# Seventeen one-column activations ahead of ScalarE's function switches, and one half of a norm taken before the first silu

## Chip, cores and metric

One Trainium2 chip, eight NeuronCores, each running the same program on its own 1024 tokens; the weights are the same for all. The metric is device time in microseconds of the slowest core, as the median of several runs.

## What is computed

One inference step of a two-layer backbone. Each layer is half-step SwiGLU, token mixer, half-step SwiGLU; the mixer of layer 0 is a recurrent block (RG-LRU), that of layer 1 grouped-query attention. Each of these six sub-layers reads a normalised, modulated copy of the residual stream:

```
def rmsnorm(x, g):
    y = xf * lax.rsqrt(jnp.mean(xf * xf, axis=-1, keepdims=True) + EPS)
    return (y * g)
def sub_in(x, g, m, sidx):
    return rmsnorm(x, g[sidx]) * (1 + scale) + shift
def swiglu(h, w_gu, w_down):
    gt, up = jnp.split(h @ w_gu, 2, axis=-1)
    return (jax.nn.silu(gt) * up) @ w_down
# recurrent block, per direction: r, i = sigmoid(gates)
    a = jnp.exp(LRU_C * r * log_sigmoid(lam))
    u = jnp.sqrt(1 - a * a) * (i * xc);  h = scan(a, u)
    y = (hf + hb) * jax.nn.gelu(yb)
```

Width 1024, hidden width 2816; the final output is one more norm.

## The kernel before, in words

The residual stream lies in SBUF transposed, as eight tiles (dc) of 128 channels by 1024 tokens, and the tokens are worked on in two halves (tt) of 512. Each engine has its own program, written out by hand in the order of the work, and they meet at semaphores only; an engine runs strictly in its own order. Weights come in units of 512 to 704 KB through thirteen SBUF slots: POOL's queue issues their transfers in a planned order, each once TensorE is done with the slot's last holder, and SP's queue carries inputs, constants and outputs.

**A norm** of sub-layer s (`act_norm`) is, on ScalarE: eight squares of the first half (`act_sq`, L1082), one or two of the second, then for the first half `act_rstd` (Ln at L1089, Exp at L1092, since rsqrt(v) = exp(-0.5 ln v)), eight applies (`act_apply`, L1100, scale and shift into the bf16 tile `hT`), then the second half's remaining squares and its `act_rstd`. TensorE sums the squares over channels by a matmul with ones (`pe_sumsq`, L546); VectorE multiplies by rstd ahead of each apply (`dve_xn`, L1447) through two buffers, so at most two applies run ahead. The applies of the second half stand in the next sub-layer's own program.

**A SwiGLU block** (`pe_ffn`, `act_ffn`, `dve_ffn`; blocks f = 0 to 3) has 44 steps of 16 matmuls (L571): gate and up tiles of one hidden chunk for one half, each into a PSUM bank. Five steps of the first half come first, then five of the second half, then the halves alternate; so the sixth step is the first that needs the second half's `hT`. Of each step ScalarE takes the silu (L1166), which frees the gate bank, and VectorE the product (L1562), which frees the up bank; eight banks hold four steps. Then come 2 x 8 down projections (L606), whose results VectorE adds to the residual stream (L1464), and beside them the next norm. In block 1 (the second), the second half's `act_rstd` isn't part of the norm ahead of it: six of that half's square sums run on TensorE after the first step, and ScalarE takes first silu, then `act_rstd`, then goes on; the applies stand one step later there (`k0 = 1`).

**The recurrent stage** (`pe_lru`, `act_lru`, `dve_lru`) goes through eight channel chunks dc. ScalarE's order for one chunk: where dc is odd, two Gelus (L1189); the convolution's own tap of the next chunk (`conv_own`, L1197), which waits for TensorE and for a VectorE product two chunks back (L1622); four Tanhs for the gates (L1216), each freeing a pair of banks; two Exps (L1220), a square (L1223), a square root (L1225). VectorE does the rest of the convolution, the scans and products; TensorE the input projections (L701), gates (L714) and some modulation vectors (L505), whose weights are streamed in between.

**Tables.** ScalarE evaluates functions from a table that holds a set of them. Square, Identity and Copy need no load of their own anywhere in this trace, and Ln and Exp share a load; Silu, Sqrt, Gelu and, after a root, Tanh have loads ahead of them. The kernel doesn't write loads: they are inserted right ahead of the activation that needs another set, behind that activation's waits.

In the down projections of block 2, TensorE also begins attention's projections (`pe_front`), and in those of block 3 it turns the first half of the final output for storing (`pe_y`).

Of the kernel before, what the change touches and what calls it, by code (L numbers as in the profile page):

```python
# [6 lines left out]
F32 = mybir.dt.float32  # L7
BF16 = mybir.dt.bfloat16
ALU = mybir.AluOpType
AF = mybir.ActivationFunctionType  # L10
# [3 lines left out]
DC = 8  # L14
# [57 lines left out]
def build_program():  # L72
    nc = bass.Bass("TRN2", target_bir_lowering=False)
    PE, ACT, DVE, POOL, SP = nc.tensor, nc.scalar, nc.vector, nc.gpsimd, nc.sync
# [41 lines left out]
    with stack:  # L116
# [8 lines left out]
        def sb(name, shape, dt, on=None):  # L125
            return (on or stack).enter_context(nc.sbuf_tensor("s_" + name, shape, dt))
# [94 lines left out]
        qh = sb("qh", [128, 1], F32)  # L221
# [16 lines left out]
        ssqq = [sb(f"ssqq{k}", [128, NH], F32) for k in range(2)]  # L238
        rc = sb("rc", [128, 8], F32)
        rtok = sb("rtok", [128, 4], F32)  # L240
        sq = [sb(f"sq{i}", [128, H], BF16) for i in range(4)]
        rstd = sb("rstd", [128, T], F32)
        with contextlib.ExitStack() as es:
# [92 lines left out]
        def half(tt):  # L336
            return slice(tt * H, (tt + 1) * H)
# [183 lines left out]
        def wait_square_used(eng, s, i):  # L521

            tt, dc = divmod(i, DC)
            if added(s, tt) and dc < N_ADDED:
                eng.wait_ge(sq_added[s], (N_ADDED - 1) * tt + max(dc, 1))
            else:
                eng.wait_ge(sq_summed[s], by_pe(s, tt, dc))
# [541 lines left out]
            return ps[b], full[b], n + 1  # L1069


        def act_sq(s, tt, dc):
            i = tt * DC + dc
            if s == 0:
                ACT.wait_ge(x_lo if dc < 4 else x_hi, 4 * (tt + 1))
            else:
                ACT.wait_ge(x_new[s - 1], i + 1)
            if i >= 4:
                wait_square_used(ACT, s, i - 4)
            elif s > 0:  # L1080
                wait_square_used(ACT, s - 1, 15)
            ACT.activation(out=sq[i % 4][:], in_=xT[:, dc, half(tt)], func=AF.Square).then_inc(squared[s], 1)  # L1082

        def act_rstd(s, tt):
            p, _, _ = whole(("ss", s, tt))
            wait_square_used(ACT, s, 8 * tt + 7)
            if s > 0:
                ACT.wait_ge(xn_at[s - 1], 16)
            ACT.activation(out=rstd[:, half(tt)], in_=p[:], func=AF.Ln, bias=eps_sb[:, 0:1],  # L1089
                           scale=1.0 / D).then_inc(rstd_at[s], 1)  # L1090
            ACT.wait_ge(rstd_at[s], 2 * tt + 1)
            ACT.activation(out=rstd[:, half(tt)], in_=rstd[:, half(tt)], func=AF.Exp,  # L1092
                           scale=-0.5).then_inc(rstd_at[s], 1)
# [16 lines left out]
        def act_norm(s, lead, whole_norm=True):  # L1110


            for dc in range(DC):
                act_sq(s, 0, dc)
            for dc in range(lead):
                act_sq(s, 1, dc)
            act_rstd(s, 0)
            if s < N_FIN:
                for dc in range(DC):
                    act_apply(s, 0, dc)  # L1120
            for dc in range(lead, DC):
                act_sq(s, 1, dc)
                if s == N_FIN and 2 <= dc < 6:
                    act_y(dc - 2)
                if s == N_FIN and dc == 4:
                    act_raw(0)
                    act_raw(1)
                if s == N_ATT:
                    act_front(dc)
            if whole_norm:  # L1130
                act_rstd(s, 1)
# [23 lines left out]

        def act_ffn(f):
            s = N_FFN[f]
            k0 = 1 if f == 1 else 0
            for k in range(2 * FC):
                for dc in [range(4), range(4, 6), range(6, 8)][k - k0] if k0 <= k < k0 + 3 else ():  # L1160
                    act_apply(s, 1, dc)
                p, s_full, n = whole(("gu", f, k, 0))
                ACT.wait_ge(s_full, n)
                if k >= 4:
                    ACT.wait_ge(prod_at[f], k - 3)
                ACT.activation(out=sg[k % 4][:], in_=p[:], func=AF.Silu).then_inc(silu_at[f], 1)  # L1166
                if k0 == 1 and k == 0:
                    act_rstd(s, 1)
                if f == 2 and k == 38:
                    ACT.wait_ge(nb_at, 15)  # L1170
                    ACT.activation(out=nbias[:], in_=bm1[:, 3:4], func=AF.Sqrt).then_inc(nb_root, 1)
            act_norm(s + 1, 1, f < 3)

        def act_lru():
            s = N_LRU
            for dc in range(DC):
                act_apply(s, 1, dc)

            def pair(key):

                b, n = banks.at[key]
                return ps_s[b // 2], full[b], n + 1

            def gelu(dc):
                p, s_full, n = pair(("gy", dc))
                ACT.wait_ge(s_full, n)
                if dc >= 4:
                    ACT.wait_ge(y_at, 2 * (dc - 3))
                ACT.activation(out=gy[dc % 4][:], in_=p[:], func=AF.Gelu_apprx_tanh).then_inc(gy_at, 1)  # L1189

            def conv_own(dc):

                p, s_full, n = pair(("x", dc))
                ACT.wait_ge(s_full, n)
                if dc >= 2:
                    ACT.wait_ge(lru_at, LRU_STEP * (dc - 2) + 1)
                ACT.activation(out=xc[dc % 2][:], in_=p[:], func=AF.Identity, bias=convb_sb[:, dc:dc + 1],  # L1197
                               scale=convw_sb[:, 1, dc:dc + 1]).then_inc(c0_at, 1)

            conv_own(0)  # L1200
            conv_own(1)
            for dc in range(DC):
                k = dc % 2

                for n_ in (dc - 1, dc) if dc % 2 == 1 else ():
                    gelu(n_)
                if 2 <= dc + 1 < DC:
                    conv_own(dc + 1)
                for d in range(2):
                    for gi in range(2):  # L1210
                        i = dc * 4 + d * 2 + gi
                        p, s_full, n = pair(("gate", i))
                        ACT.wait_ge(s_full, n)
                        if dc >= 2 and d == 0 and gi == 0:
                            ACT.wait_ge(y_at, 2 * (dc - 1))
                        ACT.activation(out=(ra if gi == 0 else iu)[k][:, d, :], in_=p[:], func=AF.Tanh,  # L1216
                                       bias=hgb[:, d * 2 + gi, dc:dc + 1], scale=0.5).then_inc(gate_at, 1)
                for d in range(2):
                    ACT.wait_ge(gate_at, dc * 4 + d * 2 + 1)
                    ACT.activation(out=ra[k][:, d, :], in_=ra[k][:, d, :], func=AF.Exp, bias=Lc[:, d, dc:dc + 1],  # L1220
                                   scale=Lc[:, d, dc:dc + 1]).then_inc(a_at, 1)
                ACT.wait_ge(a_at, dc * 2 + 2)
                ACT.activation(out=tm[k][:], in_=ra[k][:], func=AF.Square).then_inc(asq_at, 1)  # L1223
                ACT.wait_ge(asq_at, dc + 1)
                ACT.activation(out=tm[k][:], in_=tm[k][:], func=AF.Sqrt, bias=qh[:, 0:1],  # L1225
                               scale=-0.25).then_inc(root_at, 1)

            act_norm(s + 1, 2, False)

        def act_q(tc, hf):  # L1230
# [318 lines left out]

        def dve_ffn(f):  # L1550
            s = N_FFN[f]
            k0 = 1 if f == 1 else 0
            if k0 == 0:
                for dc in range(4):
                    dve_xn(s, 1, dc)
            if f == 1:
                DVE.wait_ge(st_outs, 16)
            for k, (j, tt) in enumerate(steps):
                p, s_full, n = whole(("gu", f, k, 1))
                DVE.wait_ge(s_full, n)  # L1560
                DVE.wait_ge(silu_at[f], k + 1)
                DVE.tensor_tensor(out=act[tt][:, j, :], in0=sg[k % 4][:], in1=p[:],  # L1562
                                  op=ALU.mult).then_inc(prod_at[f], 1)

                for dc in ([range(4)] * k0 + [range(4, 6), range(6, 8)])[k] if k < 2 + k0 else ():
                    dve_xn(s, 1, dc)
                for m in mods_after(f, k):
                    dve_mod(m)
                if f == 2 and k == 14:
                    dve_bound_cached()  # L1570
                if f == 2 and k == 20:
                    dve_bound_largest()
                if f == 2 and k == 30:
                    dve_bound_product()
            if f == 2:
                dve_bound_bias()
            dve_out(s, ("dn", f), 0.5, 1, f)
# [599 lines left out]
```

## Time and profile before

| | us |
|---|---|
| three runs, median (lowest to highest) | 1412.29 (1411.85 to 1413.34) |
| the profiled execution's own time | 1410.74 |
| its span on the slowest core | 1409.7 |
| spans of the eight cores | 1403.3 to 1409.7 |
| TensorE matmuls busy (share of the span) | 1284.9 (91%) |
| VectorE busy | 548.9 (39%) |
| ScalarE busy | 539.2 (38%) |
| GpSimd busy | 137.1 (10%) |

The span runs from the first to the last instruction of a core; the execution's own time is 1.04 us longer. Busy shares are means over stages with different limits, so a stage is read from its own timeline. Matmul ends are modelled and reach a little into the next start. A row's bracket gives the idle time just ahead of an instruction and what ended it.

### The profile page before, as it was taken

The page shows a single profiled execution, that of the slowest core. Times are in us where ns is not written, and L with a number is a line of the kernel's source. Part 1 is how long each engine was busy: PE and PEld are TensorE (multiplying, and loading weights), DVE is VectorE, ACT ScalarE, POOL GpSimd, SP SyncE. Part 2 cuts the span into 40 slices and gives each one's busy share as a digit, 9 for nine tenths or more (in the row PEclk, how much of TensorE's full clock was granted, in tenths as well). Part 3 has the DMA queues.
Part 4 walks back from the last instruction along what each step waited for, and adds up shares of the span by engine and source line. Part 5 has one row for each costly group of instructions (what it writes and reads, how often), then busy time and mean ns, then how long its engine had stood idle before and what let it go on. Part 6 is the DMA issues. An engine that isn't in the chain of part 4 may idle for free.

```text
span 1409.7 us, 21429 instructions; the slowest of 8 cores (1403.3 to 1409.7 us)
## 1 busy us (share of the span) xinstructions
PE 1284.9 (91%) x7696; PEld 639.2 (45%) x7696; DVE 548.9 (39%) x924; ACT 539.2 (38%) x713; POOL 137.1 (10%) x236
## 2 busy tenths in 40 slices
PE   3799999957767999999999999998899999999997
PEld 2344444423323444444444444455666644444443
DVE  2412222357998521122332222258655453121233
ACT  3711111349996631111341112144688754111112
POOL 2111100002322000000001111110000010000000
PEclk9799999977777999999999999999999999999998
DMA  8999871216999954551438999950300337463002
GB/s 190 169 171 165 137 124 16 38 30 72 122 139 147 172 101 82 105 93 21 75 55 140 165 150 147 170 96 16 61 2 2 61 62 117 78 107 57 1 16 105
DMA packets 41662, 133.14 MB, mean 94 GB/s; under 512 B 7704, under 2 KB 10960, under 8 KB 41432
## 3 DMA queue, kind: packets, MB, share of 16 engines
q0 software_dynamic: 33168, 119.81, 53.0%
q1 hardware_dynamic: 7664, 11.73, 2.5%
q8 instruction: 66, 1.08, 0.3%
q10 hardware_dynamic: 728, 0.23, 0.1%
q14 instruction: 36, 0.29, 0.1%
HBM read 245.22 MB, written 6.32 MB: 178 GB/s over the span
## 4 chain that ended last, share of the span: by engine, by line
PE 78%; ACT 8%; DVE 6%; issue 4%; DMA 2%; ACTq 1%; DVEq 0%; POOLq 0%
PE pss L571 40%; PE pss L606 20%; PE pss L959 3%; PE pss L701 3%; PE pss L817 3%; PE pss L984 2%; PE pss L915 2%; ACT s_hT L1100 2%; DMA s_unit<-mod_w 2%; DVE s_xn L1447 1%; PE pss L488 1%; PE pss L546 1%; PE pss L750 1%; ACT s_PT L1301 1%; PE pss L714 1%
## 5 line engine op out<-in xcount | busy, mean ns | idle before, releaser
L571 PE MATMUL pss<-s_hT,s_unit 128*128 128x512 bf16 x2816 | 615.4, 380 | 8.3 <-ACT s_hT L1100 5.6
L571 PEld LDWEIGHTS pss<-s_hT,s_unit 128*128 128x128 bf16 x2816 | 274.0, 98 | 337.5 <-issue 13.2
L606 PE MATMUL pss<-s_act,s_unit 128*128 128x512 bf16 x1408 | 308.9, 379 | 0.0
L1562 DVE TENSOR_TENSOR s_act<-s_sg,pss 128x512 bf16<-128x512 f32 x176 | 120.6, 688 | 466.5 <-PE pss L571 434.0
L1166 ACT ACTIVATE s_sg<-pss 128x512 f32<-128x512 f32 x176 | 104.3, 596 | 452.8 <-PE pss L571 452.7
L606 PEld LDWEIGHTS pss<-s_act,s_unit 128*128 128x128 bf16 x1408 | 137.2, 98 | 161.8
L1082 ACT ACTIVATE s_sq<-s_xT 128x512 bf16<-128x512 f32 x104 | 63.6, 626 | 277.7 <-DVE s_xT L1464 268.9
L1464 DVE SCALAR_TENSOR_TENSOR s_xT<-pss,s_coefg,s_xT 128x512 f32<-128x512 f32 x96 | 70.9, 749 | 209.4 <-PE pss L606 185.8
L1301 ACT ACTIVATE s_PT<-pss,s_maskb 128x1024 bf16<-128x1024 f32 x96 | 103.2, 1111 | 27.6 <-PE pss L959 26.2
L2021 POOL DMA_DIRECT2D s_unit<-ffn_w_gu x88 | 46.8, 539 | 518.8 <-PE pss L571 204.7
L701 PE MATMUL pss<-s_hT,s_unit 128*128 128x512 bf16 x256 | 66.5, 424 | 8.9 <-ACT s_hT L1100 7.4
L1100 ACT ACTIVATE s_hT<-s_xn,s_coef 128x512 bf16<-128x512 f32 x84 | 63.7, 806 | 26.1 <-DVE s_xn L1447 26.1
L1447 DVE TENSOR_TENSOR s_xn<-s_xT,s_rstd 128x512 f32<-128x512 f32 x84 | 56.2, 689 | 39.8 <-ACT s_rstd L1092 30.1
L984 PE MATMUL pss<-s_Vt,s_PT 128*128 128x129 bf16 x768 | 60.5, 222 | 0.7 <-DVE s_osc L1869 0.6
L2019 POOL DMA_DIRECT2D s_unit<-mod_w x72 | 38.7, 544 | 223.8 <-PE pss L701 77.4
L984 PEld LDWEIGHTS pss<-s_Vt,s_PT 128*128 128x128 bf16 x768 | 51.6, 99 | 18.4 <-issue 2.7
L714 PE MATMUL pss<-s_xcb,s_gw 128*128 128x512 bf16 x64 | 24.4, 496 | 36.3 <-ACT s_ra L1216 22.2
L817 PE MATMUL pss<-s_unit,s_hT 128*128 128x256 bf16 x384 | 46.0, 277 | 3.9 <-DVE s_hT L1851 2.3
L701 PEld LDWEIGHTS pss<-s_hT,s_unit 128*128 128x128 bf16 x256 | 27.3, 108 | 48.5 <-issue 25.9
L959 PE MATMUL pss<-s_qT,s_kT 128*128 128x512 bf16 x128 | 39.0, 389 | 6.4 <-ACT s_PT L1301 3.8
L817 PEld LDWEIGHTS pss<-s_unit,s_hT 128*128 128x128 bf16 x384 | 37.9, 99 | 13.1 <-issue 5.5
L750 PE MATMUL pss<-s_yT,s_unit 128*128 128x512 bf16 x128 | 33.2, 418 | 5.2 <-DVE s_yT L1644 2.6
(178 smaller groups left out, 852.8 us busy)
## 6 DMA issues: line engine op xcount, KB each, us to landing
s_unit<-ffn_w_gu POOLq DMA_DIRECT2D x88, 512.0 KB, 9.8
s_unit<-mod_w POOLq DMA_DIRECT2D x72, 512.0 KB, 12.0
s_unit<-ffn_w_down POOLq DMA_DIRECT2D x32, 704.0 KB, 8.1
s_xtok<-xin SPq DMA_DIRECT2D x8, 512.0 KB, 11.1
s_unit<-lru_w_in POOLq DMA_DIRECT2D x16, 256.0 KB, 6.7
s_unit<-att_w_qkv POOLq DMA_DIRECT2D x6, 512.0 KB, 16.1
s_unit<-lru_w_out POOLq DMA_DIRECT2D x4, 512.0 KB, 9.3
s_unit<-att_w_o POOLq DMA_DIRECT2D x4, 512.0 KB, 7.1
```

The source lines that it names most:

```text
L571: mm = PE.matmul(ps[b][:], sv[:, dc, g, :], hT[:, dc, half(tt)], start=(dc == 0), stop=(dc == DC - 1))
L606: mm = PE.matmul(ps[b][:], sv[:, fc, :], act[tt][:, fc, :], start=(fc == 0), stop=(fc == FC - 1))
L701: mm = PE.matmul(ps[b - 1 + tt][:], sv[:, d2, :], hT[:, d2, half(tt)], start=(d2 == 0), stop=(d2 == DC - 1))
L817: mm = PE.matmul(ps[b][:, h2 * 256:(h2 + 1) * 256], hT[:, dc, tc * 128:(tc + 1) * 128], sv[:, dc, :], start=(dc == 0), stop=(dc == DC - 1))
L959: mm = PE.matmul(ps[b0 + j][:], key, qT[:, g * 4 + j * 2:g * 4 + j * 2 + 2, sg_ * SEG:(sg_ + 1) * SEG], start=True, stop=True)
L984: mm = PE.matmul(po, PT[i % 3][:, a * 128:(a + 1) * 128], Vt[:, kc, g, 0:HD + 1], start=(kc == 0 and a % 3 == 0), stop=(kc == KC - 1 and a ...
L1100: ACT.activation(out=hT[:, dc, half(tt)], in_=xn[i % 2][:], func=AF.Identity, bias=coef[:, 1, dc:dc + 1], scale=coef[:, 0, dc:dc + 1]).the ...
L1166: ACT.activation(out=sg[k % 4][:], in_=p[:], func=AF.Silu).then_inc(silu_at[f], 1)
L1301: ACT.activation(out=PT[i % 3][:], in_=ps_s[i % 2][:], func=AF.Exp, bias=mb[:, col:col + 1], scale=SCALE).then_inc(p_at, 1)
L1447: DVE.tensor_tensor(out=xn[i % 2][:], in0=xT[:, dc, half(tt)], in1=rstd[:, half(tt)], op=ALU.mult).then_inc(xn_at[s], 1)
L1464: DVE.scalar_tensor_tensor(out=xT[:, do, half(tt)], in0=p[:], scalar=coefg[:, do:do + 1], in1=xT[:, do, half(tt)], op0=ALU.mult, op1=ALU.a ...
L1562: DVE.tensor_tensor(out=act[tt][:, j, :], in0=sg[k % 4][:], in1=p[:], op=ALU.mult).then_inc(prod_at[f], 1)
```

## The change

`act_load_set(func)` is one activation on a 128x1 column of a constant, into a column of a new 128x32 tile that nobody reads. It has no wait of its own. It is called 17 times: with Ln at the start of each `act_norm` (five), with Silu at the start of each SwiGLU block (four), with Tanh at the start of the recurrent stage, after the second half's applies, and after each root but the last with Gelu or Tanh, whichever the next chunk begins with (seven). In block 1 the second half's `act_rstd` is taken before the first silu, and the applies and VectorE's normalisations stand at the same steps as in the other blocks.

```
         rtok = sb("rtok", [128, 4], F32)
+        dummy = sb("dummy", [128, 32], F32)
...
+        dummies = itertools.count()
+
+        def act_load_set(func):
+
+            i = next(dummies)
+            ACT.activation(out=dummy[:, i:i + 1], in_=qh[:, 0:1], func=func)
...
         def act_norm(s, lead, whole_norm=True):
+            act_load_set(AF.Ln)
             for dc in range(DC):
                 act_sq(s, 0, dc)
...
         def act_ffn(f):
             s = N_FFN[f]
-            k0 = 1 if f == 1 else 0
+            if f == 1:
+                act_rstd(s, 1)
+            act_load_set(AF.Silu)
             for k in range(2 * FC):
-                for dc in [range(4), range(4, 6), range(6, 8)][k - k0] if k0 <= k < k0 + 3 else ():
+                for dc in [range(4), range(4, 6), range(6, 8)][k] if k < 3 else ():
                     act_apply(s, 1, dc)
...
                 ACT.activation(out=sg[k % 4][:], in_=p[:], func=AF.Silu).then_inc(silu_at[f], 1)
-                if k0 == 1 and k == 0:
-                    act_rstd(s, 1)
...
+            act_load_set(AF.Tanh)
             conv_own(0)
             conv_own(1)
...
                 ACT.activation(out=tm[k][:], in_=tm[k][:], func=AF.Sqrt, bias=qh[:, 0:1],
                                scale=-0.25).then_inc(root_at, 1)
+                if dc + 1 < DC:
+                    act_load_set(AF.Gelu_apprx_tanh if dc % 2 == 0 else AF.Tanh)
...
         def dve_ffn(f):
             s = N_FFN[f]
-            k0 = 1 if f == 1 else 0
-            if k0 == 0:
-                for dc in range(4):
-                    dve_xn(s, 1, dc)
+            for dc in range(4):
+                dve_xn(s, 1, dc)
...
-                for dc in ([range(4)] * k0 + [range(4, 6), range(6, 8)])[k] if k < 2 + k0 else ():
+                for dc in [range(4, 6), range(6, 8)][k] if k < 2 else ():
                     dve_xn(s, 1, dc)
```

## Rows read from the trace of the kernel before

**Rows 1.** The page's span, and its groups of the two SwiGLU matmuls.

```profile
span 1409.7 us, 21429 instructions; the slowest of 8 cores (1403.3 to 1409.7 us)
...
L571 PE MATMUL pss<-s_hT,s_unit 128*128 128x512 bf16 x2816 | 615.4, 380 | 8.3 <-ACT s_hT L1100 5.6
...
L606 PE MATMUL pss<-s_act,s_unit 128*128 128x512 bf16 x1408 | 308.9, 379 | 0.0
```

**Rows 2.** ScalarE's groups by form: busy us, mean ns of one, idle before.

```profile
L1089 ACT ACT_TABLE_LOAD x7 | 9.0, 1283 | 0.1
...
L1171 ACT ACTIVATE s_nbias<-s_bm 128x1 f32<-128x1 f32 x1 | 0.2, 204 | 0.0
```

**Rows 3.** ScalarE's timeline, entry of the recurrent stage: start, length, instruction, idle before.

```profile
311.41 1.28 ACT L1216 ACT_TABLE_LOAD   x1 [4.18 <-PE pss L714]
```

**Rows 4.** The same, three Tanh loads of the recurrent loop.

```profile
341.48 2.00 ACT L1225 ACTIVATE s_tm<-s_tm,s_qh 128x2048 f32<-128x2048 f32 x1
343.39 1.19 ACT L1197 ACTIVATE s_xc<-pss,s_cpack 128x1024 f32<-128x1024 f32 x1
344.59 1.28 ACT L1216 ACT_TABLE_LOAD   x1
...
378.16 1.20 ACT L1197 ACTIVATE s_xc<-pss,s_cpack 128x1024 f32<-128x1024 f32 x1 [0.88 <-DVE s_iu L1622]
...
412.40 1.20 ACT L1197 ACTIVATE s_xc<-pss,s_cpack 128x1024 f32<-128x1024 f32 x1 [0.69 <-DVE s_iu L1622]
```

**Rows 5.** Windows of the recurrent stage: PE, PEld, DVE, ACT, POOL busy; PEclk, DMA, GB/s.

```profile
360.00:380.00 20.00, 11.80 (x133) 5.82 (x130) 17.98 (x18) 17.64 (x15) 6.94 (x9) 0.85 0.86 127
```

**Rows 6.** The chain that ended last, in the recurrent stage: start, us, what.

```profile
362.27 11.39 DMA s_unit<-mod_w
```

**Rows 7.** ScalarE's timeline, recurrent stage's end and block 1's start.

```profile
468.23 0.63 ACT L1082 ACTIVATE s_sq<-s_xT 128x512 bf16<-128x512 f32 x1 [1.31 <-DVE s_xT L1464]
468.88 1.28 ACT L1089 ACT_TABLE_LOAD   x1
470.17 0.69 ACT L1089 ACTIVATE s_rstd<-pss,s_eps_sb 128x512 f32<-128x512 f32 x1
...
493.41 1.28 ACT L1166 ACT_TABLE_LOAD   x1
...
500.27 1.52 ACT L1100 ACTIVATE s_hT<-s_xn,s_coef 128x512 bf16<-128x512 f32 x2 [1.49 <-DVE s_xn L1447]
```

**Rows 8.** TensorE's timeline over block 1's first five steps.

```profile
479.44 3.61 PE L571 MATMUL pss<-s_hT,s_unit 128*128 128x512 bf16 x16 [1.21 <-ACT s_hT L1100]
...
484.14 0.90 PE L546 MATMUL pss<-s_sq,s_ones_b 128*128 128x512 bf16 x2 [0.22 <-ACT s_sq L1082]
484.89 13.97 PE L571 MATMUL pss<-s_hT,s_unit 128*128 128x512 bf16 x64
501.94 10.30 PE L571 MATMUL pss<-s_hT,s_unit 128*128 128x512 bf16 x47 [3.07 <-ACT s_hT L1100]
```

**Rows 9.** ScalarE's timeline, block 2's start.

```profile
718.43 0.63 ACT L1092 ACTIVATE s_rstd<-s_rstd 128x512 f32<-128x512 f32 x1
720.09 1.52 ACT L1100 ACTIVATE s_hT<-s_xn,s_coef 128x512 bf16<-128x512 f32 x2 [1.03 <-DVE s_xn L1447]
...
724.62 0.60 ACT L1166 ACTIVATE s_sg<-pss 128x512 f32<-128x512 f32 x1
...
730.19 1.52 ACT L1100 ACTIVATE s_hT<-s_xn,s_coef 128x512 bf16<-128x512 f32 x2 [1.49 <-DVE s_xn L1447]
```

**Rows 10.** TensorE's timeline, sixth step of blocks 2 and 3.

```profile
731.85 13.33 PE L571 MATMUL pss<-s_hT,s_unit 128*128 128x512 bf16 x61 [0.54 <-ACT s_hT L1100]
...
1178.05 12.25 PE L571 MATMUL pss<-s_hT,s_unit 128*128 128x512 bf16 x56 [0.82 <-ACT s_hT L1100]
```

**Rows 11.** TensorE's timeline, down projections of blocks 2 and 3.

```profile
933.92 3.65 PE L817 MATMUL pss<-s_unit,s_hT 128*128 128x256 bf16 x32 [1.53 <-ACT s_hT L1100]
...
1367.57 0.24 PE L640 MATMUL pss<-s_ones_b,s_sq 128*128 128x1 bf16 x4 [1.22 <-ACT s_sq L1082]
```

More of the change, by code:

```diff
@@ L1 @@
 import contextlib
+import itertools
 import numpy as np
```

## The prediction

> **What bounds the kernel now.** I read the page's head and its groups first. TensorE's matmul groups show where it waits: in the gate-and-up projections (L571) it idles 8.3 us, 5.6 of them for ScalarE's normalised activations `hT`, and in the down projections (L606) 0.0 [rows 1]. So in the four SwiGLU blocks, ScalarE counts only at the edges of a block. The page prices a table load at 1283 ns and a one-column activation at 204 ns [rows 2]. Then I read ScalarE's timeline at every load, to see whether the engine had idled just before it and who waited afterwards; then TensorE's timeline, where the idle time that names ScalarE says how much an earlier ScalarE can return. Last come the windows and the chain of waits in the recurrent stage, where no single engine is the bound.
>
> **Prices.** A square ends at 468.86 and the Ln behind its load can start at 470.17: 1.31 us [rows 7]. Without a load, neighbours overlap: the root ends at 343.48, the next activation starts at 343.39 [rows 4]. So a load off the chain is worth up to 1.31 + 0.09 = 1.40, and a placeholder costs 0.20 - 0.09, about 0.12. Matmul ends are modelled and run about 0.15 into the next start (484.14 + 0.90 = 485.04, next start 484.89) [rows 8], so a listed TensorE idle time is 0.15 too short.
>
> The Trainium skill (ScalarE: Activation LUTs, What ACT_TABLE_LOAD costs) adds a drain of about 1.38 us, 2.66 us for a switch. Here the whole step from square to Ln is 1.31, so I use the row; what the page's price would make of the sum stands with the rivals.
>
> **The change, part by part.**
>
> *Recurrent stage, entry.* The first Tanh's load comes 4.18 us after ScalarE fell idle, once the gate matmuls are there, and TensorE waits behind it for the banks [rows 3]. Moved ahead of the convolution it lies in idle time: 1.29 gained, the load and its gap.
>
> *Recurrent stage, loop.* Seven loads move ahead of the waits that follow a root. Of the three Tanh loads, the first (344.59) had no idle time ahead: the load only swaps with the convolution, and the placeholder and a lost overlap cost 0.16 [rows 4]. In the other two the convolution waited 0.88 and 0.69 for VectorE; the load now lies in that wait, less the placeholder's part: +0.74 and +0.5 [rows 4]. Of the four Gelu ones, three are followed by a wait for TensorE that takes up the 0.12, the last costs 0.12. Entry and loop come to 2.25. The stage is tight: in one 20 us window VectorE is 17.98 and ScalarE 17.64 us busy and DMA at 0.86 [rows 5], and the chain runs through a weight transfer of 11.39 us [rows 6]. That transfer is issued when TensorE frees a slot, so most of the shift should pass through it. Ends: 0, if transfers hold the old beat; 1.29 + 0.88 + 0.69 = 2.9, if placeholders are free. I take 2.0, near the worked value.
>
> *Norm ahead of the second SwiGLU block, first half.* The load at 468.88 goes into the idle time after the last root: up to 1.40. The row chain behind it ends at TensorE's wait of 1.21 [rows 8], so 1.21 + 0.15 = **1.36**. Ends 1.0 and 1.4.
>
> *Second SwiGLU block, start.* Now: load, first silu, load, Ln, Exp, four applies, load (493.41), second silu, until the last apply ends at 500.27 + 1.52 = 501.79 and TensorE, idle for 3.07, resumes at 501.94 [rows 7, 8]. Two loads vanish and the first silu no longer sits in front. The moved step is two activations; it issues no DMA and passes nothing on SP's or POOL's queue. New, without the shift just counted: TensorE's last square sum ends at about 485.0 [rows 8], Ln at 485.15 (0.69, a gap of 0.09, Exp of 0.63) [rows 7, 9], so Exp ends at 486.56, load to 487.85, placeholder, first apply 487.98. In the third block the first four applies start at 720.09, and its silu load comes as the fourth ends, 1.29 ahead of the silu at 724.62, hence 3.22 for the four; from that first silu to the end of the last apply (731.71) it is 7.09 [rows 9]. So: first silu at 491.1, last apply ends at 498.2. TensorE's 64 matmuls end at 498.86, really 498.7 [rows 8]: half a microsecond after the data. So the whole idle time goes, 3.07 + 0.15 = **3.22**. What is queued behind the added wait: on ScalarE all silus, on VectorE the first product behind four normalisations. TensorE wants the first silu's bank and product's bank for its fifth step, three steps of 3.45 (a quarter of 13.97 less 0.15) after 484.89, at 495.2; the silu takes 0.60 [rows 9], and even a product twice as long is done by 493. Ends: 2.2, if each step of the chain takes 10% longer, and 3.3.
>
> *Third and fourth blocks, start.* The silu load moves behind the Exp (ends 719.06), where 1.03 is idle until the first apply; load and placeholder end at 720.46, 0.37 later than that apply started, and the 1.40 at the silu goes: 1.0 gained on ScalarE [rows 9]. TensorE's waits are 0.54 and 0.82 [rows 10], so **0.69** and **0.97**. Next late is TensorE itself. Ends 0.4 and 0.7; 0.6 and 1.0.
>
> *Norm ahead of attention, and final norm.* In the down projections before these, TensorE runs attention's projections, or the output transposes, as soon as the first half is normalised, and waits 1.53 and 1.22 [rows 11]. The Ln load ahead of that goes into idle time: **1.40** (limited by the load) and 1.22 + 0.15 = **1.37**. Ends 1.0 and 1.5 each.
>
> *At nothing:* the Ln loads in the first two blocks' down projections, where TensorE has no wait at all [rows 1], and the first block's silu load, which lies under the first five matmul steps; without that cover each placeholder costs 0.12.
>
> **Sum:** 2.0 + 1.36 + 3.22 + 0.69 + 0.97 + 1.40 + 1.37 = 11.0 us. The profiled execution took 1410.74 us, its span 1409.7 [rows 1]; 1410.74 - 11.0 = 1399.7. The median of the three runs is 1.55 higher, so the forecast is 1412.29 - 11.0 = **1401.3**.
>
> **Rivals.**
>
> 1. *Transfers pace the recurrent stage.* For: DMA is the longest piece of the chain there [rows 6]. Against: they are issued by a TensorE that would be earlier. The 2.0 is lost: gain 9.0, 1403.3.
> 2. *The delayed first silu becomes the new wait in the second block.* If the four applies run so late that the first product misses 495.2, TensorE stalls at its fifth step instead of its sixth. For: the wait stands in front of everything. Against: over 2 us of slack. With half the 3.22 lost: gain 9.4, 1402.9.
> 3. *Placeholders bring loads instead of moving them (slower).* If the load chosen for a placeholder serves a set that the next real function isn't in, it loads again. Place: the recurrent loop, 8 placeholders there, ScalarE 17.64 of 20 us busy. Price 8 x 1.40 = 11.2, plus 0.12 each, 12.2; outside it the early loads save nothing, and of the second block's 3.22 the two vanished loads remain, some 2.6. Time 1412.29 + 12.2 - 2.6 = 1421.9. It decides from the second double load in that loop on, if nothing else is gained. Against: between Ln and Exp, and Tanh and Exp, no load stands now, so the choice serves both, and the placeholder asks for the same function. It is also the case in which the change doesn't do what it says.
> 4. *A switch costs more than the row, and a moved one returns more.* Mechanism: a drain hidden in the neighbours' rows. TensorE's waits cap all terms but entry (+1.38) and attention (+0.28): gain 12.7, 1399.6. That is the rule of the Trainium skill's page named above (2.66 us for a switch). Against: 1.31 from square to Ln [rows 7].
> 5. *Little is left:* VectorE, as busy as ScalarE, or another core sets the end: gain under 2.8, about 1411.
>
> **How the numbers follow.** Forecast as worked: 0.62. Rival 1: 0.18. Rival 2: 0.08. Rival 3: 0.03. Rival 4: 0.04. Rival 5: 0.05. The gains reach from 7.4 (rivals 1 and 2 together, 1404.9) to 13.9 (rival 4 with every term at its high end, 1398.4); with the scatter of the three runs, 0.4 below and 1.05 above their median, that is 1398 to 1406. A change of 0.2%, 2.8 us, is about what a measurement of this kernel can tell from none. Faster by more: 0.62 + 0.18 + 0.08 + 0.04 = 0.92; within it 0.05; slower 0.03.
>
> **What would show it.** Right: two loads fewer in all; no load between the Tanh's wait and the Tanh at the recurrent stage's entry; TensorE's idle time for `hT` in L571 down from 5.6 us to under 0.5; in the second block no idle time at the sixth step, with the first silu some 3 to 4 us later than its matmuls; the waits of 1.53 and 1.22 at 0.3 or less. Rival 1: weight transfers in the recurrent stage land at the old distances and its length is unchanged. Rival 2: TensorE waits for ScalarE's silu or VectorE's product at the fifth step. Rival 3: more loads than before. The prediction is wrong if these waits go and the time does not follow, that is, if a wait of the same length appears behind them, in the attention stage above all.

## The result and the profile after

The changed kernel took 1397.75 us in the median of five runs (1397.21 to 1398.64), the kernel before 1411.85 in the same comparison (1409.71 to 1413.34): a ratio of 0.9899 [0.9888, 0.991], 14.1 us less. The forecast was 11.0 less, 1401.3, with a range that ended at 1398: the direction was right, the size too small. Medians and ratios here and below leave out executions in which part of the chip ran at a lower granted clock throughout. The profiled execution took 1398.64 us, its span 1397.6. The code has moved down a little: L571 is now L573, L606 L608, L1089 L1098, L1100 L1109, L1166 L1178, L1216 L1227; the placeholder is L1079.

The page's span and its groups of the two SwiGLU matmuls, after:

```profile
span 1397.6 us, 21444 instructions; the slowest of 8 cores (1393.8 to 1397.6 us)
...
L573 PE MATMUL pss<-s_hT,s_unit 128*128 128x512 bf16 x2816 | 615.1, 380 | 2.4 <-DMA s_unit<-ffn_w_gu 2.4
...
L608 PE MATMUL pss<-s_act,s_unit 128*128 128x512 bf16 x1408 | 308.9, 379 | 0.0
```

Beside [rows 1] the 5.6 us of idle time for `hT` are gone; what is left in L573 waits for a weight. The page is that of core 5, the slowest after the change; the timelines below are of core 7, like the rows of before. ScalarE's groups by form (busy, mean ns of one, idle before):

```profile
L1079 ACT ACT_TABLE_LOAD x17 | 21.8, 1283 | 0.3
L1236 ACT ACT_TABLE_LOAD x8 | 10.3, 1283 | 0.6
L1231 ACT ACT_TABLE_LOAD x4 | 5.1, 1283 | 0.1
L1079 ACT ACTIVATE s_dummy<-s_qh 128x1 f32<-128x1 f32 x17 | 3.4, 203 | 0.2
```

Each of the 17 placeholders has one load ahead of it. With the 8 and 4 shown and five single ones that is 34 loads, 36 before. ScalarE's timeline on core 7, entry and one turn of the recurrent loop, then the second block's start (start, length, instruction, idle before):

```profile
298.94 1.28 ACT L1079 ACT_TABLE_LOAD   x1
300.23 0.20 ACT L1079 ACTIVATE s_dummy<-s_qh 128x1 f32<-128x1 f32 x1
...
311.28 1.11 ACT L1227 ACTIVATE s_ra<-pss,s_hgb 128x1024 f32<-128x1024 f32 x1 [4.18 <-PE pss L716]
...
374.45 1.28 ACT L1079 ACT_TABLE_LOAD   x1
375.75 0.20 ACT L1079 ACTIVATE s_dummy<-s_qh 128x1 f32<-128x1 f32 x1
376.16 1.21 ACT L1207 ACTIVATE s_xc<-pss,s_cpack 128x1024 f32<-128x1024 f32 x1 [0.20 <-DVE s_iu L1633]
...
463.42 0.67 ACT L1098 ACTIVATE s_rstd<-pss,s_eps_sb 128x512 f32<-128x512 f32 x1
...
479.25 0.63 ACT L1101 ACTIVATE s_rstd<-s_rstd 128x512 f32<-128x512 f32 x1
479.90 1.28 ACT L1079 ACT_TABLE_LOAD   x1
481.19 0.20 ACT L1079 ACTIVATE s_dummy<-s_qh 128x1 f32<-128x1 f32 x1
481.30 1.50 ACT L1109 ACTIVATE s_hT<-s_xn,s_coef 128x512 bf16<-128x512 f32 x2
...
484.41 0.58 ACT L1178 ACTIVATE s_sg<-pss 128x512 f32<-128x512 f32 x1
```

The Tanh at entry starts at the end of its wait; in [rows 3] a load stood there. In the loop the wait for VectorE is 0.20 where [rows 4] have 0.88, since the load lies in it. The Ln at 463.42 follows its square without a load between them [rows 7]; two sets, not four, are loaded around the second block's first silu. TensorE on core 7, at the starts of blocks 1, 2 and 3 and at the two waits of [rows 11]:

```profile
472.72 3.62 PE L573 MATMUL pss<-s_hT,s_unit 128*128 128x512 bf16 x16
...
477.42 0.90 PE L548 MATMUL pss<-s_sq,s_ones_b 128*128 128x512 bf16 x2 [0.22 <-ACT s_sq L1091]
478.17 22.01 PE L573 MATMUL pss<-s_hT,s_unit 128*128 128x512 bf16 x101
...
709.82 25.42 PE L573 MATMUL pss<-s_hT,s_unit 128*128 128x512 bf16 x117
...
921.90 3.65 PE L819 MATMUL pss<-s_unit,s_hT 128*128 128x256 bf16 x32
...
1154.69 20.67 PE L573 MATMUL pss<-s_hT,s_unit 128*128 128x512 bf16 x95
...
1354.70 0.24 PE L642 MATMUL pss<-s_ones_b,s_sq 128*128 128x1 bf16 x4
```

The brackets of 1.21 and 3.07 [rows 8], 0.54 and 0.82 [rows 10], 1.53 and 1.22 [rows 11] have no counterpart. Where else the time went down is told by the length of each stage. A stage is cut out by the starts of the matmuls at its two edges; the table gives means over the eight cores of the two profiled executions.

| stage (after less before) | forecast, us | measured, us |
|---|---|---|
| first gate matmul to end of last root | -2.0 | -2.2 (133.21 to 130.98) |
| from there to the start of the output projection's last group of matmuls | 0 | -1.0 (31.16 to 30.14) |
| into block 1 (norm, first half) | -1.36 | -1.37 |
| block 1, start to sixth step | -3.22 | -3.18 |
| block 1, behind the sixth step | 0 | -0.64 (0 on five cores, -1.7 on cores 0, 3, 6) |
| block 2 / block 3, start | -0.69 / -0.97 | -0.71 / -0.99 |
| ahead of attention / final norm | -1.40 / -1.37 | -1.42 / -1.40 |
| attention, none of it changed | 0 | +1.6 (187.06 to 188.70) |

Every edge of a SwiGLU block came within 0.05 us of its term. Two stages got shorter that the sum had at nothing. Attention's length is scatter: 186.5 to 188.7 in the means of the sixteen profiles of this study, 187.8 when the kernel before was profiled a second time and 188.0 for the changed one.

### The profile page after: what moved, and what is told of

It is laid out like the page before. It is cut to its first block, busy times and chain, and to the rows that moved or that the text cites. A ratio compares the mean times of both kernels' runs of the same rounds, so it can differ in the third digit from the quotient of the medians.

```text
span 1397.6 us, 21444 instructions; the slowest of 8 cores (1393.8 to 1397.6 us)
## 1 busy us (share of the span) xinstructions
PE 1280.5 (92%) x7696; PEld 638.0 (46%) x7696; DVE 548.5 (39%) x924; ACT 538.0 (38%) x728; POOL 136.6 (10%) x236
## 4 chain that ended last, share of the span: by engine, by line
PE 81%; ACT 6%; DVE 4%; DMA 4%; issue 3%; POOL 0%; SPq 0%; DVEq 0%; ACTq 0%; POOLq 0%
PE pss L573 44%; PE pss L608 22%; PE pss L961 3%; PE pss L819 3%; PE pss L986 2%; PE pss L917 2%; DMA s_unit<-ffn_w_gu 2%; PE pss L752 1%; PE pss L490 1%; PE pss L703 1%; DMA s_xtok<-xin 1%; DMA s_unit<-mod_w 1%; ACT s_ra L1231 1%; ACT s_ra L1227 1%; ACT s_PT L1314 1%
## 5 line engine op out<-in xcount | busy, mean ns | idle before, releaser
L573 PE MATMUL pss<-s_hT,s_unit 128*128 128x512 bf16 x2816 | 615.1, 380 | 2.4 <-DMA s_unit<-ffn_w_gu 2.4
L573 PEld LDWEIGHTS pss<-s_hT,s_unit 128*128 128x128 bf16 x2816 | 274.1, 98 | 330.9 <-issue 6.5
L608 PE MATMUL pss<-s_act,s_unit 128*128 128x512 bf16 x1408 | 308.9, 379 | 0.0
L1178 ACT ACTIVATE s_sg<-pss 128x512 f32<-128x512 f32 x176 | 104.2, 595 | 451.9 <-PE pss L573 449.7
L608 PEld LDWEIGHTS pss<-s_act,s_unit 128*128 128x128 bf16 x1408 | 137.1, 98 | 161.9
L1109 ACT ACTIVATE s_hT<-s_xn,s_coef 128x512 bf16<-128x512 f32 x84 | 64.0, 807 | 22.8 <-DVE s_xn L1460 22.5
L819 PEld LDWEIGHTS pss<-s_unit,s_hT 128*128 128x128 bf16 x384 | 38.0, 100 | 12.2 <-issue 4.0
```

Source lines behind the costliest of these rows:

```text
L573: mm = PE.matmul(ps[b][:], sv[:, dc, g, :], hT[:, dc, half(tt)], start=(dc == 0), stop=(dc == DC - 1))
L608: mm = PE.matmul(ps[b][:], sv[:, fc, :], act[tt][:, fc, :], start=(fc == 0), stop=(fc == FC - 1))
L819: mm = PE.matmul(ps[b][:, h2 * 256:(h2 + 1) * 256], hT[:, dc, tc * 128:(tc + 1) * 128], sv[:, dc, :], start=(dc == 0), stop=(dc == DC - 1))
L1109: ACT.activation(out=hT[:, dc, half(tt)], in_=xn[i % 2][:], func=AF.Identity, bias=coef[:, 1, dc:dc + 1], scale=coef[:, 0, dc:dc + 1]).the ...
```

## The experiments

Two theories of the missing 3 us. **A:** TensorE's granted clock fell to half behind two of its waits (called a fall from here on), and after the change seldom or never does. **B:** the recurrent stage returned more than its 2.0, because moved loads are worth more there than the rows say.

**Both kernels again.** `after_again` is the changed kernel, `before_again` the kernel before.

> The changed kernel a second time. Theory A (the steps as worked out, plus a faster TensorE in the recurrent stage): block edges give back 9.1 us on every core (1.37, 3.2, 0.7, 1.4, 1.0, 1.4), ScalarE's chain through the recurrent stage 2.2, its output projection 1.0, so 12.3 in all, and the 14.1 of the medians is partly scatter: this time between 11.5 and 13. Theory B (there is a gain of some 2 us that no step of mine has): again 14 or more, and a stage whose length changes on all eight cores shows it. The attention stage was 1.6 us longer after the change, in the mean of the cores, though nothing in it was changed: theory A has it scatter (0 to 0.5 this time), a rival has it a cost of the change (1.6 again).

> The kernel before once more, for a second profile of all eight cores. Clock theory: on some cores, not always the same ones, TensorE's granted clock falls to half for a stretch right after the 3.07 us wait in the second SwiGLU block, and that block is 158.9 us long there and 157.2 elsewhere; in the changed kernel it was 154.0 on all sixteen core profiles. Attention: 187.1 us in the mean of the cores the first time, 187.7 to 188.7 in the five variants; if that is scatter, some 187.8 here, if the variants slow it, 187.1 again.

Measured: 0.9925 [0.9898, 0.9953], an interval widened by one run of 1410.42 beside four from 1397.01 to 1398.86; and 0.9994 [0.9977, 1.001] for the kernel before against itself. The effect is there again, and the first set of runs was no lucky one.

**Its two halves alone.** `lru_only` is the kernel before with the eight placeholders of the recurrent stage (Tanh at entry, seven in the loop); `edges_only` is the changed kernel without those eight.

```
-            act_load_set(AF.Tanh)
             conv_own(0)
...
-                if dc + 1 < DC:
-                    act_load_set(AF.Gelu_apprx_tanh if dc % 2 == 0 else AF.Tanh)
```

> The kernel before with the eight placeholders of the recurrent stage alone (Tanh at its entry, seven behind the roots). Theory A: in the mean of the cores the last root ends 2.2 us earlier after the first gate matmul, the output projection is up to 1.0 shorter, time 2.2 to 3.3 below the kernel before. Rival 1 of the prediction (weight transfers pace the stage): under 0.5. If the excess over the prediction lies in this stage, 4 to 5.

> The changed kernel without the eight placeholders of the recurrent stage: Ln and Silu placeholders and the reordered norm stay. Theory A: 9.1 us below the kernel before, the recurrent stage as before. If the parts don't add up (a stage behind gives back or takes more), it differs from the changed kernel by something other than what the run of the recurrent placeholders alone gains, by over 1.5.

Measured: 0.9978 [0.9969, 0.9987], 1408.5 against 1411.9, so -3.4; and 0.9927 [0.9915, 0.9939], 1401.2, so -10.7. By the medians they add up to the whole 14.1, by the ratios to 13.4, and both are above the prediction's terms, 2.0 and 9.0. So the missing part isn't in one place.

**The reorder without placeholders** (`reorder_only`): the kernel before, with only the `act_rstd` ahead of the first silu and the applies at their usual steps; beside the changed kernel it lacks all seventeen placeholders, this one among them:

```
             if f == 1:
                 act_rstd(s, 1)
-            act_load_set(AF.Silu)
             for k in range(2 * FC):
```

> The kernel before with the second SwiGLU block's norm taken before the first silu, and no placeholder anywhere. Theory A: two of the four loads there go, but the silu load comes behind four applies, so the last apply ends at 499.2 on the old scale and TensorE still waits 0.5 at its sixth step: 2.6 us gained of 3.2. Rival 2 of the prediction (the late first silu stalls the fifth step): TensorE waits ahead of the fifth step, gain under 1.6.

Measured: 0.998 [0.997, 0.9989]. Block 1 takes 155.04 us from its first matmul to its down projections on all cores, 154.00 in the changed kernel. The 1.04 between them is a wait that the changed kernel hasn't got. Up to the sixth step the block is 2.15 us shorter than in the kernel before, which lies between the two expectations (2.6, and under 1.6). TensorE's timeline on core 0 of this run:

```profile
479.92 7.07 PE L573 MATMUL pss<-s_hT,s_unit 128*128 128x512 bf16 x32
487.88 12.46 PE L573 MATMUL pss<-s_hT,s_unit 128*128 128x512 bf16 x57 [0.89 <-ACT s_sg L1176]
```

And ScalarE's:

```profile
485.84 1.28 ACT L1176 ACT_TABLE_LOAD   x1
487.13 0.60 ACT L1176 ACTIVATE s_sg<-pss 128x512 f32<-128x512 f32 x1
```

That is rival 2's wait: TensorE stands until the first silu is done (487.13 + 0.60). It stands after 16 + 32 matmuls, ahead of the fourth step, where the forecast had the fifth. In the changed kernel the first silu ends at 484.41 + 0.58 = 484.99, and the fourth step's matmuls start at 485.13, 0.06 us later than the regular distance: there is no room left, where the forecast saw over 2 us. Without the Silu placeholder the reorder isn't worth its whole term.

**The clock behind the second block's wait** (`before_fill_f1`): the kernel before, with TensorE kept busy in the wait of 3.07; the filler's results are overwritten by the sixth step.

```
+                    if f == 1 and k == EARLY and g == 0:
+                        for i in range(14):
+                            PE.matmul(ps[b][:], sv[:, i % DC, 0, :], hT[:, i % DC, half(0)], start=True, stop=True)
                     if j == 0 and (f > 0 or tt > 0):
                         PE.wait_ge(h_at[s], 8 * (tt + 1))
```

> The kernel before with 14 extra matmuls in the second SwiGLU block ahead of the sixth step's wait, into the bank which that step overwrites; ScalarE is as before. Clock theory: no fall of the clock there on any core, the block 157.2 us on all of them, and the time 0.5 to 1.7 below the kernel before, without any change of ScalarE. Rival (the 1.7 us on some cores come from something else, a transfer or ScalarE): still 158.9 on some cores, time the same.

Windows at the end of the wait (PE, PEld, DVE, ACT, POOL busy with counts; PEclk; DMA share; GB/s), the kernel before on core 0:

```profile
498.00:503.00 5.00, 4.56 (x14) 1.80 (x15) 1.29 (x2) 1.86 (x4) 0.00 (x0) 0.66 0.00 0
503.00:508.00 5.00, 5.00 (x25) 2.28 (x24) 1.32 (x2) 0.60 (x1) 0.79 (x2) 1.00 0.22 29
```

The same on core 7:

```profile
502.00:507.00 5.00, 5.00 (x24) 2.28 (x25) 1.97 (x3) 1.35 (x3) 0.53 (x1) 1.00 0.00 0
```

This run, core 0, TensorE's timeline, with the filler in L568, and then the window behind it:

```profile
498.48 3.19 PE L568 MATMUL pss<-s_hT,s_unit 128*128 128x512 bf16 x14
501.75 13.54 PE L574 MATMUL pss<-s_hT,s_unit 128*128 128x512 bf16 x60
```

```profile
501.70:506.70 5.00, 4.90 (x22) 2.28 (x24) 1.97 (x3) 1.46 (x3) 0.53 (x1) 1.00 0.01 3
```

The wait is as long on cores 0 and 7, 3.08 and 3.07 us. Behind it core 0 has a mean granted clock of 0.66 (part of the window at 0.5, the 1.2 GHz level), with 14 matmuls where the next window has 25, though only 0.44 us of the wait lie in it; core 7 stays at 1.00. So block 1 takes 158.9 us on cores 0, 3 and 6 and 157.2 on the others. With the wait filled it takes 157.17 to 157.21 on all eight. The time: 0.9984 [0.9975, 0.9993], 2.3 us less on the slowest core, where 0.5 to 1.7 were expected, and 1.1 in the mean of the cores. So theory A is shown for this place. The Trainium skill (TensorE: Matmul & The Clock Gate, What's actually happening) says that a gate lets through half of the clock's pulses when TensorE has been idle, and puts them at 1.2 and 2.4 GHz; the granted clocks of 0.5 and 1.00 in these runs agree.

**The same in the recurrent stage** (`after_fill_lru`): the changed kernel with 12 such matmuls at each of four waits of the stage: ahead of the third pair of gate matmuls of three chunks, and ahead of the output projection (there into bank 7).

```
                     i = dc * 4 + ab
+                    if ab == 2 and dc in (2, 4, 6):
+                        for _ in range(12):
+                            PE.matmul(ps[0][:], gw[:, 0, dc, :], xcb[dc % 2][:, half(0)], start=True, stop=True)
...
+            PE.wait_ge(gate_at, 4 * DC)
+            for _ in range(12):
+                PE.matmul(ps[7][:], ones_b[:], yT[:, 0, half(0)], start=True, stop=True)
```

> The changed kernel with 12 extra matmuls at each of four waits of TensorE in the recurrent stage (three in the chunk loop, ahead of the third gate; one ahead of the output projection), into banks that are overwritten later. Clock theory: the input projections of the stage, 65.0 us of matmul time now against 59 at full clock, come down, and the stage from the first gate to the end of the output projection, 161.2 us, shortens by 1 to 4. Rival (the stage's length hangs on ScalarE, VectorE and transfers alone): same length, or longer by what the fillers delay the gates.

Measured: the time is 0.9892 [0.9879, 0.9905], not told apart from the changed kernel's. The input projections' matmuls were busy for 63.2 us in the mean of the cores where the changed kernel has 65.5, but the last root ended at 130.56 instead of 130.98, and the output projection took 30.68 instead of 30.14, with a fall on four cores instead of one: the stage as a whole is no shorter. So TensorE's speed in the input projections isn't what it waits for, and the expected 1 to 4 us are a miss.

**The recurrent stage's parts.** `loop_only`: the kernel before with the seven loop placeholders; `entry_only`: with the one at entry; `after_no_loop`: the changed kernel without the seven. The lines are those of the diff above, the last two there being the loop's.

> The kernel before with the seven placeholders behind the roots alone. By the steps of the prediction they are worth 0.95 (-0.16, +0.74, +0.5, -0.12) and the one at the entry 1.29: here the last root ends 0.5 to 1.0 earlier after the first gate matmul, against 2.3 for all eight. Rival: the weight transfers, which the entry's shift starts earlier, pace the loop: 0 to 0.3.

> The kernel before with the one Tanh placeholder at the recurrent stage's entry. The prediction's step: 1.29, whole, so the last root ends 1.3 earlier after the first gate matmul than the 133.0 of the kernels without recurrent placeholders. Rival (the entry carries nearly all of the stage's gain, since the loop's seven alone moved the last root by about nothing): 2.0 or more.

> The changed kernel without the seven placeholders behind the roots. By the prediction's steps they are worth 0.95, so 1398.5 where the changed kernel takes 1397.5. By the run of the seven alone they are worth nothing: same time, last root at 131.0 after the first gate matmul as in the changed kernel. If they work only together with the entry's: last root 0.7 or more later.

All lengths are means over the eight cores, in us. The last root's end is counted from the first gate matmul, the output projection from there to the start of its last group of matmuls; "wait" is TensorE's wait for the last product in it. The last two columns count the cores with a fall, which shows as a projection of over 30.5 us or a block 1 of over 158.

| run | ratio | last root's end | output projection | wait | projection over 30.5 us | block 1 over 158 us |
|---|---|---|---|---|---|---|
| before | - | 133.21 | 31.16 | 2.74 | 6 cores | 3 cores |
| before_again | 0.9994 [0.9977, 1.001] | 132.76 | 31.02 | 3.03 | 4 | 5 |
| loop_only | 0.9993 [0.9984, 1.0002] | 133.06 | 30.14 | 2.02 | 1 | 8 |
| entry_only | 0.9984 [0.9969, 0.9999] | 131.40 | 31.17 | 2.67 | 7 | 5 |
| lru_only | 0.9978 [0.9969, 0.9987] | 130.73 | 30.32 | 1.97 | 2 | 7 |
| after_no_loop | 0.9917 [0.9904, 0.9929] | 131.62 | 30.99 | 2.60 | 6 | 0 |
| after | 0.9899 [0.9888, 0.991] | 130.98 | 30.14 | 1.86 | 1 | 0 |

The seven profiles in which ScalarE's program for this stage is the old one have the last root at 132.8 to 134.0, so a few tenths between two rows are no result. The loop's placeholders alone don't move the last root: the 0.95 forecast for them is a miss in that form. With the entry they bring 0.6 to 0.7, and the entry alone 1.4 to 1.8, so both together are the 2.0 to 2.25 that was worked out. The rest of `lru_only`'s gain lies behind the root, in the output projection, and it comes with the loop's placeholders.

**The clock behind the output projection's wait** (`before_fill_out`): the kernel before, with ten matmuls into an unused bank ahead of TensorE's wait for the last product's part. That wait is 2.54 us on core 7 of the kernel before and 1.02 on core 7 of the changed one.

```
+            PE.wait_ge(gate_at, 4 * DC)
+            for _ in range(10):
+                PE.matmul(ps[7][:], ones_b[:], yT[:, 0, half(0)], start=True, stop=True)
             PE.wait_ge(y_at, 2 * DC - 1)
             for do in range(AHEAD):
                 part(0, do, [DC - 1])
```

> The kernel before with 10 extra matmuls of TensorE in its wait of 2.54 us for the last product, ahead of the last part of the recurrent stage's output projection, into a bank that is overwritten later; ScalarE is as before. Clock theory: on most cores of the kernel before, TensorE's clock falls to half for a stretch right behind that wait; with the wait filled it stays up, and the time from the last root's end to the end of the output projection, 31.2 us in the mean of the cores before and 30.2 in the changed kernel, becomes 30.3 or less. Rival: it stays at 31, so the rest of the stage's gain is no matter of the clock.

Core 5, TensorE's timeline, the kernel before:

```profile
450.98 5.85 PE L750 MATMUL pss<-s_yT,s_unit 128*128 128x512 bf16 x14 [3.94 <-DVE s_yT L1654]
```

The window there:

```profile
451.00:456.00 5.00, 5.00 (x12) 1.71 (x13) 4.57 (x8) 2.52 (x4) 3.17 (x6) 0.50 0.91 137
```

This run on core 5, the same two views, with the filler in L762:

```profile
450.67 2.32 PE L762 MATMUL pss<-s_yT,s_ones_b 128*128 128x512 bf16 x10
453.22 3.43 PE L750 MATMUL pss<-s_yT,s_unit 128*128 128x512 bf16 x14 [0.23 <-DVE s_yT L1657]
```

```profile
453.00:457.00 4.00, 3.69 (x17) 1.59 (x18) 3.89 (x8) 2.15 (x4) 2.67 (x6) 1.00 1.04 152
```

The same 14 matmuls take 5.85 us at a granted clock of 0.50 and 3.43 at 1.00. With the wait filled the projection takes 29.75 to 29.96 us on every core. But the time is only 0.9991 [0.9976, 1.0006], and a reason is in block 1: it now takes over 158 us on seven cores, where the two profiles of the kernel before have three and five. The fall turned up at the next long wait. The six profiles in which the wait of 3.07 is neither filled nor removed bear this out: of 28 cores without a fall in the output projection 26 had one in block 1; of 20 cores that had the first, 9 had the second too.

**Both waits filled** (`before_fill_both`).

> The kernel before with both fillers: 14 matmuls ahead of the sixth step of the second SwiGLU block, and 10 ahead of the last product's part in the recurrent stage's output projection; nothing else changes. If TensorE's clock behind these two waits is what the forecast's sum of 11.0 left out: block 1 takes 157.2 us from first gate matmul to down projections on all eight cores, the output projection 30.0 or less from the last root's end on all eight, and the time falls by 2.5 to 3.3 us, to about 1409; the changed kernel is then 11 to 11.6 us faster than this one, as the sum said. If the missing 3 us lie elsewhere: both stage lengths as said, but a time of 1411.5 or more.

Measured: 157.17 to 157.18 and 29.75 to 29.97 on all cores, as said; a ratio of 0.998 [0.9965, 0.9994], 2.8 us less with an interval from 0.8 to 4.9, and a median of 1409.93 against 1412.3. By the ratios the changed kernel is 0.9899 / 0.998 = 0.9919 of this one, 11.4 us; the sum said 11.0. The medians differ by 12.2, the mean spans of all eight cores (1405.8 and 1394.7, over all runs) by 11.1. So the two falls are most of what was missing; up to about 1 us of the slowest core's time isn't settled.

**One more load moved** (`after_dc7`): the changed kernel with an Exp placeholder behind the last chunk's Gelus; and `after_dc7_fill`, the same with the fillers of `after_fill_lru`.

```
+                if dc == DC - 1:
+                    act_load_set(AF.Exp)
```

> The changed kernel with one more placeholder, Exp, behind the last chunk's Gelus, where ScalarE waits 1.10 for the gates; the load of 1.28 ahead of that chunk's Exps goes. Theory: the four Tanhs start 0.3 later, the Exps 1.0 earlier, the last root ends 1.0 earlier, and the time is 1.0 below the changed kernel. Rival: VectorE's scan of the chunk before, or its clock-bound neighbour TensorE, ends last: under 0.3.

> The changed kernel with the Exp placeholder behind the last chunk's Gelus and 12 filler matmuls at the four waits of the recurrent stage. If the two add: last root's end at 129.6 to 130.0 after the first gate matmul (131.0 in the changed kernel), output projection 29.96 on all cores, a time of 1396.0 to 1396.6. If what is gained there is given back in attention's stage, whose length varies by 1 to 2 us from core to core: the same stage lengths, but 1397 to 1398.

Measured: 0.9897 [0.9885, 0.991], with the last root at 130.00, 1.0 earlier as expected, though the median of 1397.1 is only 0.6 below the changed kernel's; and 0.9886 [0.9871, 0.9902], 1396.1 us in the median of three runs, with the last root at 128.91 and the output projection at 29.92. The second is the fastest version here, by 1.6 us in the medians, but its interval and the changed kernel's overlap: not told apart.

## Why the prediction was too small

Two terms of the sum failed, each for the same reason: it took TensorE's matmuls behind a wait at their old length.

- **Second block's start, 3.22:** mis-sized. The wait itself measured 3.18. "So the whole idle time goes" counted what TensorE lost in the wait and not what it lost behind it: 1.7 us at half the clock, on three of the cores in one profile of the kernel before and on five in the other, and on none in the changed kernel. The rows were of core 7, the slowest profiled, where no fall stands behind that wait; core 0, 0.1 us shorter, had it.
- **Recurrent stage, 2.0:** mis-sized, in two ways. To the last root's end it measured 2.2, so the chain of ScalarE came out as worked; but its split was off, as the loop's 0.95 is 0 without the entry's earlier start, and 0.6 to 0.7 with it. And the sum ended at the root, with the output projection behind it at nothing; there another 1.0 went, as ten of 16 cores had a fall before and three of 16 after, each 1.3 to 2.5 us long.
- **Does it add up?** Of the 16 cores in the two profiles of the kernel before, twelve had one fall, three both and one none. In the mean of the cores the falls cost 2.0 us before and 0.3 after; with the edges and ScalarE's chain as measured, 11.3, that gives 13.0. The mean of the eight spans went from 1407.6 (all runs of the kernel before) to 1394.7 (the five of the changed one), 12.9. The metric is the slowest core, and that lost 14.1. The rest lies in how far the slowest core stands above the mean, 3.5 us over all runs of the kernel before and 2.0 in the five of the changed one, and why that went down isn't shown. Stages that the change doesn't touch differ from core to core by more, the first SwiGLU block by 157.5 to 161.1 us.
- **Right:** 1.36, 0.69, 0.97, 1.40 and 1.37, each within 0.05; two loads fewer; nothing for the Ln loads of the first two blocks.
- **Right by luck:** the room of the first silu in block 1. It was priced against the fifth step, and the fourth is the one that waits; the term came out whole because the silu ends just in time.
- **Rivals.** 1: no, the stage became shorter. 2: its wait is real, and appeared in `reorder_only` for 1.04 us; with the placeholder it is 0.06. 3: no, 34 loads; but the argument against it misread the rows, as four loads do stand between Tanh and Exp, in the odd chunks (L1220, now L1231). 4: its time was the nearest, 1399.6, but not by its mechanism: the entry alone brought 1.4 to 1.8 and attention's norm 1.42, near the row's 1.40. By the 2.66 us that the Trainium skill (ScalarE: Activation LUTs, What ACT_TABLE_LOAD costs) gives for a switch, the estimate was 1.29 + 1.38 = 2.67 for the entry and 1.40 + 0.28 = 1.68 for attention's norm; the measurement decides for the row. 5: no.

Theory B falls: where a chain of ScalarE could be followed, moved loads returned what the rows said within the scatter, and nothing like the 2 us more that B needs.

The loop's placeholders keep the clock up in the output projection, and the table's column of waits shows one thing that they change: TensorE's wait for the last product is 1.9 to 2.0 us long in the mean with them, 2.6 to 3.0 without. With them TensorE begins the projection 3.5 to 3.9 us ahead of the last root's end instead of 4.3 to 4.6, and the wait ends 9.8 us behind it in either case. But the length alone doesn't decide: in `before_again` a wait of 2.25 us on core 7 was followed by a granted clock of 0.5, and one of 3.12 on core 3 was not. What decides on a given core stays open.

## What to carry to other kernels

A wait of the matmul engine has two prices, its own length and the granted clock behind it: compare the counts of matmuls per window behind the wait, on every core and not on the slowest alone, before a term is limited to the idle time. A fall that is prevented at one wait can turn up at the next, so here both had to be filled or removed before it was gone. A one-column activation is a cheap way to place a table load (about 0.1 us net: 0.20 long, and the next starts 0.09 before its end), worth as much as the wait that it takes away, here up to 1.4; before an activation is pushed back behind others, count which step really needs its bank.

## What was not expected of the hardware

- The same wait of 3.07 us was followed by a granted clock of 0.5 on three cores in one execution, on five in another, and on eight in `loop_only`: each of these costs 1.3 to 1.7 us, in work that is the same on all cores.
- With the clock kept up at the first of two waits, the fall came at the second: on three and five cores before, seven in `before_fill_out`, eight in `loop_only`, none once both were filled.
- In the recurrent stage a higher clock cut the input projections' busy time by 2.3 us, and the way to the last root by only 0.4, which is within the scatter.
